# Loading keys and values of paged attention as separate transfers

**Profile.** One profiled execution on the slowest core, in us unless ns is written; L12 is line 12 of the kernel. 1 busy time (PEld: TensorE's weight loads), 2 busy tenths in 40 slices (PEclk: granted clock), 3 DMA queues, 4 the chain that ended last, 5 costly groups with the idle time before them and its releaser, 6 DMA issues. The chain is left out here.

```text
span 2542.1 us, 39581 instructions
## 1 busy us (share of the span) xinstructions
PE 2374.0 (93%) x14938; PEld 2051.4 (81%) x14938; DVE 1159.1 (46%) x2613; ACT 665.5 (26%) x1176; POOL 573.4 (23%) x404
## 2 busy tenths in 40 slices
PE   4989999999999998899879987698999999999997
PEld 3689999999999964476534443597999999999995
DVE  7773333333333343678655662416433333333336
ACT  3241111111111043578156761205111111111102
POOL 2202222122211014100055653110222211222111
PEclk8989999999999999999989998899999999999998
DMA  9811110111011043162120059301211011111101
GB/s 407 340 51 67 50 50 33 50 50 50 19 47 50 0 145 105 62 200 90 58 67 15 20 143 325 144 1 50 83 50 50 19 47 50 50 50 50 50 0 68
DMA packets 69172, 206.60 MB, mean 81 GB/s; under 512 B 9588, under 2 KB 31636, under 8 KB 56532
## 3 DMA queue, kind: packets, MB, share of 16 engines
q1 hardware_dynamic: 58992, 185.20, 20.2%
q0 software_dynamic: 6080, 15.19, 1.8%
q10 hardware_dynamic: 4004, 4.96, 0.6%
HBM read 188.52 MB, written 16.13 MB: 81 GB/s over the span
## 5 line engine op out<-in xcount | busy, mean ns | idle before, releaser
L838 PE MATMUL ps<-f_hhi,f_whi 128*128 128x352 f32 x2112 | 683.7, 324 | 11.8 <-DVE f_hlo L295 11.5
L839 PE MATMUL ps<-f_hhi,f_wlo 128*128 128x352 f32 x2112 | 677.5, 321 | 0.0
L840 PE MATMUL ps<-f_hlo,f_whi 128*128 128x352 f32 x2112 | 677.0, 321 | 0.0
L807 POOL TENSOR_TENSOR f_wlo<-f_raw,f_whi 128x2048 fp32r<-128x2048 f32 x62 | 285.5, 4606 | 1206.5 <-ACT f_whi L763 1043.0
L838 PEld LDWEIGHTS ps<-f_hhi,f_whi 128*128 128x128 f32 x2112 | 396.7, 188 | 15.5 <-issue 10.7
L80 DVE SCALAR_TENSOR_TENSOR xT<-ps,mod,xT 128x352 f32<-128x352 f32 (+1 forms) x552 | 313.9, 572 | 206.7 <-PE ps L860 121.6
L839 PEld LDWEIGHTS ps<-f_hhi,f_wlo 128*128 128x128 f32 x2112 | 397.5, 188 | 0.0
L840 PEld LDWEIGHTS ps<-f_hlo,f_whi 128*128 128x128 f32 x2112 | 396.5, 188 | 0.0
L858 PE MATMUL ps<-f_ahi,f_whi 128*128 128x352 f32 x1056 | 340.6, 323 | 0.0
L859 PE MATMUL ps<-f_ahi,f_wlo 128*128 128x352 f32 x1056 | 338.3, 320 | 0.0
L860 PE MATMUL ps<-f_alo,f_whi 128*128 128x352 f32 x1056 | 338.1, 320 | 0.0
(11 more groups left out here) (321 smaller groups left out, 2811.2 us busy)
## 6 DMA issues: line engine op xcount, KB each, us to landing
f_raw<-in_ffn SPq DMA_DIRECT2D x66, 1024.0 KB, 4.8
ada_raw<-in_ada SPq DMA_DIRECT2D x18, 2048.0 KB, 15.3
arena<-in_ckv SPq DMA_DIRECT2D x56, 256.0 KB, 3.7
xT<-in_ada SPq DMA_DIRECT2D x12, 1024.0 KB, 5.2
ai_w<-in_win SPq DMA_DIRECT2D x6, 1024.0 KB, 7.4
xT<-in_ckv SPq DMA_DIRECT2D x24, 256.0 KB, 2.8
xT<-in_xT SPq DMA_DIRECT2D x8, 528.0 KB, 7.4
x<-xT SPq DMA_DIRECT2D x8, 528.0 KB, 14.5
```

The source lines that it names most:

```text
L807: pool.tensor_tensor(wlo[:, a, :], raw[:, a % 2, :], whi[:, a, :].bitcast(F32), ALU.subtract).then_inc(w_lo, 1)
L838: pe.matmul(c.ps[:, bank, 0:CH], hi[:, k, side, :], hhi[:, k, col], start=(k == 0), stop=False)
L839: pe.matmul(c.ps[:, bank, 0:CH], lo[:, k, side, :], hhi[:, k, col], start=False, stop=False)
L840: last = pe.matmul(c.ps[:, bank, 0:CH], hi[:, k, side, :], hlo[:, k, col], start=False, stop=(k == KD - 1))
```

**Starting point.**

- Profiled execution: 2543.74 us, its span 2542.1 us
- TensorE busy: 2374.0 us (93%)
- Sampled attention, first score product to last value product: about 1520.6 to 1614.9 us
- DMA engines, 1540 to 1590 us, busy share by slices of 10 us: 0.91, 0.96, 1.00, 1.00, 0.97
- GB/s in these slices: 276, 325, 370, 350, 338
- A 256 KB page from SyncE to the arena, issue to landing: 3.7 us (median)
- DMA_DIRECT2D on SyncE / GpSimd: 0.346 / 0.536 us

**Reference program.**

```python
def sparse_attend(q, k_sel, v_sel, valid):
    B, T = q.shape[:2]
    s = jnp.einsum('btngd,btknd->btngk', q, k_sel).astype(jnp.float32) * (HEAD_DIM ** -0.5)
    s = jnp.where(valid[:, :, None, None, :], s, -jnp.inf)
    p = jax.nn.softmax(s, axis=-1).astype(v_sel.dtype)
    o = jnp.einsum('btngk,btknd->btngd', p, v_sel)
    return o.reshape(B, T, N_HEADS * HEAD_DIM)
...
    phys = page_table[b_idx, pidx // PAGE_SIZE] * PAGE_SIZE + pidx % PAGE_SIZE
...
    k_sel = jnp.where(is_past, flat_k[phys], k[b_idx, nidx])
    v_sel = jnp.where(is_past, flat_v[phys], v[b_idx, nidx])
    o = sparse_attend(q, k_sel, v_sel, valid)
```

**Modification.** For the last four batches a page is fetched by two transfers of half the columns, each with its own semaphores for each batch. The keys of a group are loaded once the scores of the group that had the place are computed, the values quad by quad once its value products are done. TensorE waits for all keys of a group ahead of its scores, and for all its values ahead of its first value product. The first four batches are loaded as before.

```diff
-def load_chunk(eng, c, d, b, u, ready):
+def load_chunk(eng, c, d, b, u, ready, part=slice(0, 4 * P)):
 
     dst = chunk_places(c)[b % KVR][u]
     with eng.Fori(0, 4) as i:
         page = eng.value_load(c.ptab[0:1, bass.ds(i + (b * PAGES + 4 * u), 1)], min_val=0, max_val=d.n_pages - 1)
-        eng.dma_start(dst[:, bass.ds(i, 1), :], d.ckv[bass.ds(page, 1)].rearrange("a p n -> p a n")).then_inc(ready, 16)
+        eng.dma_start(dst[:, bass.ds(i, 1), part], d.ckv[bass.ds(page, 1)].rearrange("a p n -> p a n")[:, :, part]).then_inc(ready, 16)
...
+        KEYS, VALUES = slice(0, 2 * P), slice(2 * P, 4 * P)
+
-        def load_later(eng, us, ready):
+        def load_later(eng, us, keys, vals):
             for g in range(KVR // 2, NG):
+                eng.wait_ge(s_ready, g - KVR // 2 + 1)
+                for u in us:
+                    for b in (2 * g, 2 * g + 1):
+                        load_chunk(eng, c, d, b, u, keys[b - KVR], KEYS)
                 for u in us:
                     eng.wait_ge(v_used, QUADS * (g - KVR // 2) + u + 1)
                     for b in (2 * g, 2 * g + 1):
-                        load_chunk(eng, c, d, b, u, ready[b % KVR])
+                        load_chunk(eng, c, d, b, u, vals[b - KVR], VALUES)
...
             def loaded(b):
-                pages = (16, 16, 16, 8, 24, 24, 24, 16)[b]
-                pe.wait_ge(c.kv_ready[b % KVR], 16 * pages)
-                if b >= 3:
-                    pe.wait_ge(kv_ready_pool[b % KVR], 16 * (PAGES * (b // KVR + 1) - pages))
+                if b >= KVR:
+                    pe.wait_ge(keys_sp[b - KVR], 16 * PAGES // 2)
+                    pe.wait_ge(keys_pool[b - KVR], 16 * PAGES // 2)
+                    return
+                pages = (16, 16, 16, 8)[b]
+                pe.wait_ge(c.kv_ready[b], 16 * pages)
+                if pages < PAGES:
+                    pe.wait_ge(kv_ready_pool[b], 16 * (PAGES - pages))
...
             def values(g, u):
                 pe.wait_ge(act_copied if u % 2 == 0 else dve_copied, (QUADS * g + u) // 2 + 1)
                 if g and u == 0:
                     pe.wait_ge(o_copied, g)
+                for b in (2 * g, 2 * g + 1):
+                    if b >= KVR and u == 0:
+                        pe.wait_ge(vals_sp[b - KVR], 16 * PAGES // 2)
+                        pe.wait_ge(vals_pool[b - KVR], 16 * PAGES // 2)
```

More of the change, by code:

```diff
@@ L1841, in sample_attention_phase @@
         st = sb("st", [P, 2, 8])
+        keys_sp, keys_pool = [sem(f"keys_sp{b}") for b in range(KVR, NB)], [sem(f"keys_pool{b}") for b in range(KVR, NB)]
+        vals_sp, vals_pool = [sem(f"vals_sp{b}") for b in range(KVR, NB)], [sem(f"vals_pool{b}") for b in range(KVR, NB)]
         vn_ready, qb_ready, v_used = sem("vn_ready"), sem("qb_ready"), sem("v_used")
@@ L1866, in _ @@
                 load_chunk(sp, c, d, 3, u, c.kv_ready[3])
-            load_later(sp, (0, 1), c.kv_ready)
+            load_later(sp, (0, 1), keys_sp, vals_sp)
             sp.wait_ge(o_ready, KVR // 2 + 1)
@@ L1876, in _ @@
                 load_chunk(pool, c, d, 3, u, kv_ready_pool[3])
-            load_later(pool, (2, 3), kv_ready_pool)
+            load_later(pool, (2, 3), keys_pool, vals_pool)
         @block.tensor
```

**Effect.** Change in run time: +1.4%.

The changed kernel takes 2584.76 us (median; 2582.38 to 2586.95) against 2547.52 us of the kernel before: a ratio of 1.0144, 95% interval 1.0127 to 1.0162, so some 37 us slower. The profiled execution took 2583.07 us, its span is 2581.4 us.

The account below looks back on a forecast made before the run. Issuing passes on SyncE and GpSimd were taken to bound the loads: 63 passes of 1.49 us, 3 us landing and 10.9 us of value products end at 1646.4 us, 31.5 us later; forecast 2578 us, range 2566 to 2590.

Parts of the forecast that it names:

- the pace of 1.49 us a load: SyncE's loads of the last four batches: one 256 KB page every 1.49 us, set by the loop, not a full queue.
- the sign given for it: SyncE's first loop pass, on a queue taken as idle at 1265.3 us, also takes about 1.5 us; its last 1.3.
- both stories: SyncE's 1.49 us a page comes from the issuing loop, or from the DMA engines pushing back.
- the gain from earlier keys: Third group's keys about 4 us earlier, taking away the 4.44 us wait and some 2.6 us of half-pace products.
- later waits: TensorE's waits for third group's values at about 1588 us, fourth's keys at about 1611, its values at 1635.5.
- The strongest other way: DMA engines pushing back set 1.49 us; half-size loads issue twice as fast, about 2539.5 us; faster by over 0.2%: 0.03.
- the last value load: SyncE's last load for these batches: issued at 1632.5 us after 63 passes of 1.49 us from about 1538.8.
- the end of the fourth group's values: Last value product of the sampled attention's fourth group: at 1646.4 us, 31.5 us later than before.
- The landing of the last load: From the last value load's issue to its arrival by about 1635.5 us: 3 us, under a whole page's 3.7.
- the last group's value products: Fourth group, first to last value product: 10.9 us as before, starting from 1635.5 us.

**Why the prediction was right, and what it sized too small.**

**The main cause.** The change doubled the number of loads that two engines issue in a loop, and a pass of the loop costs about 1.5 us however much it moves. SyncE's 64 half-page loads for the last four batches (the third and the fourth of four groups of two) went out one per 1.57 us, from 1541.15 to 1640.11 us, and TensorE waited for them 14.06, 12.65 and 13.53 us, where before it had waited 4.44 and 0.37. The stage of the sampled attention grew by 36.6 us, the measured time by about 37 us. What the loads move is not the cost: with half of their bytes left out and the same passes the kernel took 2582.6 us. The kernel before the change, with whole pages but its passes stretched to 3.20 us by reading the page number four times, took 2601.4. Across all kernels tried the time follows these waits:

| kernel | us per page on SyncE | waits on loads, us | time over before, us ((ratio - 1) times the median of the kernel before) |
|---|---|---|---|
| whole page per pass (before) | 1.49 | 4.81 | 0 |
| halves in written-out passes | 2 x 1.13 | 11.86 | 6.9 |
| both halves in one pass, at the old time | 2.05 | 26.64 | 25.2 |
| the change with half of its bytes left out | 2 x 1.57 | 37.14 | 35.1 |
| the change | 2 x 1.57 | 40.24 | 36.7 |
| whole page per pass, number read four times | 3.20 | 59.39 | 55.5 |

In the kernel with both halves in one pass and in the last one of the table the last load is GpSimd's, 5.5 and 4.1 us behind SyncE's, with passes of 2.17 and 3.16 us.

**That the pace of 1.49 us a load belonged to the loop and not to full DMA engines: right, but the sign given for it was misread.** Before the change both stories fitted, since the engines were 0.99 busy at 349 GB/s while the loops ran. With the change they were 0.57 busy at 167 GB/s and the issues came no faster; with half of the bytes left out they were 0.29 busy and the kernel took 2582.6 us, nearly the same. The prediction leaned on the loop's first pass, at 1265.3 us, as one on an idle queue. It was not: SyncE had issued three loads of 256 KB just ahead of it, and the DMA engines were 0.93 busy from 1265 to 1270 us. The old trace does hold the sign, 194 us later. The timeline of SyncE in the kernel before, and then the busy share (second number from the right) ahead of the loads at 1458.94 us and during them:

```profile
1263.72 1.47 SPq L1659 DMA_DIRECT2D pa_qst<-qf  x3
...
1458.94 10.84 SPq L1819 DMA_DIRECT2D arena<-in_ckv  x8
```

```profile
1455.00:1460.00 5.00, 5.00 (x30) 2.29 (x30) 4.79 (x14) 3.42 (x9) 2.71 (x3) 1.00 0.01 4
1460.00:1470.00 10.00, 10.00 (x58) 4.89 (x59) 6.54 (x21) 6.71 (x19) 7.21 (x8) 1.00 0.64 179
```

Eight loads of whole pages, begun on idle engines that they then filled only to 0.64, took 1.50 us a pass ((10.84 - 0.35) / 7), as those in the full stretch did. The Trainium skill says on its page Trainium Kernel Development and Optimization, under Key Constraints, that queues of several engines run on the same 16 DMA engines and that issuing from several only saves the sequencer's issue time; here it was that issue time which bound, with both issuers at work: 1.57 us a pass on SyncE while the DMA engines were 0.57 busy.

**That the gain from earlier keys would be real and swallowed by later waits: right.** The third group's keys were there in time: its wait of 4.44 us and its score products at half pace (1.07 against 0.62 us) are gone. But an earlier start of the keys puts their issues ahead of the values in the same two in-order loops, and the sum of passes decides when the last value arrives.

**The strongest other way, that the 1.49 us were full DMA engines holding the issuers back, so that half-size loads would issue twice as fast (2539.5 us): refuted** by the issue times. With the loops of these loads written out, which made a pass 1.13 us, the kernel took 2554.7 us, still 6.9 us more than before the change.

**The size: 2578 us against 2584.8 measured, inside the range but short; as a change, 31.5 us against 37.** The forecast put the last value load at 1632.5 us, issued from 1538.8 in steps of 1.49 us, and the end of the fourth group's values at 1646.4; they stand at 1640.1 and 1653.8. Of the 7.4 us by which that end is late, 2.3 came in ahead of the stage, where nothing is changed. The landing of the last load took 2.5 us (1640.1 to 1642.6; estimated 3), the last group's value products 11.2 us (10.9 before): both close. The mis-sized term is the pass: 1.57 us in place of 1.49, 5.2 us over 63 passes. About 1 us of it could be seen before: the 1.49 was that of sixteen loads, and SyncE's 32 loads for these batches in the old trace, from 1538.81 to 1585.49 us, took 1.51 a pass. Most of the rest came with the value loads. On SyncE four key loads took 5.97 us (1553.77 to 1559.74) and four value loads 6.38 (1565.81 to 1572.19). On GpSimd key loads end and value loads begin at 1560 us; its timeline in the changed kernel, with the idle time before each issue in brackets:

```profile
1557.44 0.54 POOL L1819 DMA_DIRECT2D arena<-in_ckv  x1 [0.99 <-issue]
1558.97 0.54 POOL L1819 DMA_DIRECT2D arena<-in_ckv  x1 [1.00 <-issue]
...
1562.17 0.54 POOL L1819 DMA_DIRECT2D xT<-in_ckv  x1 [1.06 <-issue]
1563.77 0.54 POOL L1819 DMA_DIRECT2D xT<-in_ckv  x1 [1.06 <-issue]
```

1.53 us between key loads, 1.60 between value loads. The instructions of the load's line in the same trace name what is new, with counts and ns:

```profile
L1819 POOLq ALU_OP  x32: 35/35/39, 1559.9 to 1634.9; - x32
L1819 SPq ALU_OP  x32: 37/37/41, 1565.7 to 1640.0; - x32
```

One register operation more in each of the 32 passes that load values on either engine, and in no other pass. That it is the sum for the values' offset within the page is read from the code, and its share of the longer pass was not tried by itself.

**What shorter rows cost the DMA engines: little that these runs show.** Before the change the engines moved 349 GB/s at a busy share of 0.99, with it 167 at 0.57, which by the busy share alone looks like a loss (353 against 293 GB/s for a full share). Whole pages with 2 KB rows, in the passes stretched to 3.20 us, look nearly the same as the 1 KB rows, in the same stretch of the trace:

```profile
1565.00:1590.00 25.00, 0.96 (x10) 0.27 (x8) 0.48 (x1) 0.00 (x0) 4.30 (x8) 0.58 0.52 166
```

From 1590 to 1615 us it is 165 GB/s at 0.54 there, and 171 at 0.57 in the changed kernel. So more than half of that difference goes with how full the engines are and not with the rows. The Trainium skill's page DMA: Bandwidth & Descriptors, under Bandwidth, advises batches of 1 MiB or more and shows lower bandwidth for smaller transfers. What full engines would lose with 1 KB rows no run here shows; the smaller transfer hurt through the number of issues and not through the engines.

**What to carry to other kernels.**

A transfer whose address is read from a table in a loop has a price per issue. Ahead of splitting such transfers, multiply the new number of issues by the pass time that the trace shows where the DMA engines are not full, and compare it with the window in which they must go out; where the pass sets the pace, split only with a cheaper pass. When DMA engines look full, look also whether the issuers are: here both limits stood at the same rate, and the change moved the kernel from one to the other.

**What the runs showed of the hardware that was not expected.**

- GpSimd's DMA instruction takes 0.54 us and SyncE's 0.35, yet a pass takes nearly the same, 1.53 and 1.50 us.
- A repeated read of one number from SBUF into a register costs SyncE 0.57 us in the pass ((3.20 - 1.49) / 3), while the profile shows 0.45 us of its instructions (0.268 for the load, 0.159 for the register operations behind it, 0.018 for the bounds assertion).
- The first 16 value products of the fourth group took 3.68 us in both kernels, behind a wait of 13.53 us on loads in the changed one and with no such wait in the one before: the granted clock was 0.50, the level of 1.2 GHz, in both. Ahead of them TensorE had been busy for 0.04 of 13.6 us in the changed kernel, and for 2.0 of 6.0 us in the one before. In another group of the changed kernel they took 2.36 us, with 0.81 granted on average:

```profile
1557.25 2.36 PE L1941 MATMUL ps<-arena,sa_pt 128*64 128x256 f32 x16
```
